# Splitting GpSimd's three steps on each attention weight unit into four instructions of 256 columns

## What was changed

`split` takes a number of parts. In both attentions it is called with four: the gain's multiplication, the cast and the subtraction are each four instructions of 256 columns, and the last of the four raises the semaphore. The other callers keep one part.

```diff
-            def split(slot, unit, free=None, g=None):
+            def split(slot, unit, free=None, g=None, parts=1):
+
+                w = 1024 // parts
+                cols = [slice(i * w, (i + 1) * w) for i in range(parts)]
 
                 pool.wait_ge(w_loaded[slot], 8 * (unit - slot) + 16)
...
-                    pool.tensor_tensor(v, v, par[:, c:c + n].unsqueeze(2).broadcast_to([P, n, width]),
-                                       ALU.mult).then_inc(w_gained, 1)
+                    m_ = n // parts
+                    for i in range(parts):
+                        ki = slice(i * m_, (i + 1) * m_)
+                        op = pool.tensor_tensor(
+                            v[:, ki, :], v[:, ki, :],
+                            par[:, c + i * m_:c + (i + 1) * m_].unsqueeze(2).broadcast_to([P, m_, width]), ALU.mult)
+                    op.then_inc(w_gained, 1)
                     pool.wait_ge(w_gained, order_no + 1)
...
-                pool.tensor_copy(w_hi[:, slot, :], w_raw[:, slot, :]).then_inc(w_hi_done, 1)
+                for cs in cols:
+                    op = pool.tensor_copy(w_hi[:, slot, cs], w_raw[:, slot, cs])
+                op.then_inc(w_hi_done, 1)
                 pool.wait_ge(w_hi_done, unit + 1)
-                pool.tensor_tensor(w_lo[:, slot, :], w_raw[:, slot, :], w_hi[:, slot, :].bitcast(F32),
-                                   ALU.subtract).then_inc(w_split, 1)
+                for cs in cols:
+                    op = pool.tensor_tensor(w_lo[:, slot, cs], w_raw[:, slot, cs], w_hi[:, slot, cs].bitcast(F32),
+                                            ALU.subtract)
+                op.then_inc(w_split, 1)
...
-                    split(u, u0 + u, before[u], g(u))
+                    split(u, u0 + u, before[u], g(u), 4)
...
-                    split(u % 2, u0 + u, (proj_done, ch + p.last_chunk[u - 2] + 1), g(u))
+                    split(u % 2, u0 + u, (proj_done, ch + p.last_chunk[u - 2] + 1), g(u), 4)
```

## The computation

```python
def mla_attention(h, w_down, g_q_lat, w_uq, g_kv_lat, w_ukv, w_o, cos, sin):
    ...
    q = (c_q @ w_uq).reshape(b, s, MLA_HEADS, MLA_NOPE + MLA_ROPE)
    ...
    kv = (c_kv @ w_ukv).reshape(b, s, MLA_HEADS, MLA_NOPE + MLA_V)
    ...
def shared_kv(x, g_kv, w_kv, cos, sin):
    kv = rmsnorm(x, g_kv) @ w_kv
    ...
def diff_attention(h, k, v, w_q, lam_params, g_subln, w_o, lambda_init, cos, sin):
    q = (h @ w_q).reshape(b, s, DIFF_HEADS, 2, DIFF_HEAD_DIM)
    ...
    def block(q_start, qb):
        sc = jnp.einsum('bqhcd,bkhcd->bchqk', qb.astype(jnp.float32), k32) * scale
        sc = jnp.where(chunk_causal_mask(q_start, s), sc, neg)
        p = jax.nn.softmax(sc, axis=-1)
        a = p[:, 0] - lam * p[:, 1]
        return jnp.einsum('bhqk,bkhd->bqhd', a, v32)
```

## Baseline

| what | before |
|---|---|
| median of 3 runs | 2577.45 us (2575.37 to 2578.84) |
| profiled execution | 2573.36 us, span 2571.6 us |
| PE busy | 2399.9 us (93%) |
| DVE busy | 1802.7 us (70%) |
| ACT busy | 913.9 us (36%) |
| POOL busy | 1503.7 us (58%) |
| PE busy, 112 to 404 us (first attention) | 279.83 of 292 us |
| PE busy, 1240 to 1690 us (most of the second) | 423.24 of 450 us |

### Its profile

The page is one execution under the profiler, slowest core; times in us unless marked ns, Lnnn a source line. Parts: engine busy times, 40 slices in busy tenths (PEclk is TensorE's granted clock), DMA queues, the critical chain, the costliest instruction groups (busy, mean ns, idle before and its releaser), DMA issues.

```text
span 2571.6 us, 31553 instructions
## 1 busy us (share of the span) xinstructions
PE 2399.9 (93%) x11916; PEld 1968.7 (77%) x11916; DVE 1802.7 (70%) x2043; ACT 913.9 (36%) x1553; POOL 1503.7 (58%) x1123
## 2 busy tenths in 40 slices
PE   7899999999999999996899999978999999999993
PEld 5688888778888888872678787857778888888882
DVE  3577773796777777778667767663797777767778
ACT  3344451451222222224356565662452222222222
POOL 2222114547999999975441323204637999999982
PEclk9899999999999999998999999989999999999996
DMA  4112234311111121123121212143311111112113
GB/s 156 54 58 74 83 110 173 131 58 50 49 50 50 58 65 50 50 82 121 45 66 34 74 42 74 42 164 137 133 58 58 50 50 50 50 50 66 58 39 126
DMA packets 51237, 191.98 MB, mean 75 GB/s; under 512 B 5904, under 2 KB 6416, under 8 KB 47376
## 3 DMA queue, kind: packets, MB, share of 16 engines
q1 hardware_dynamic: 39184, 148.92, 17.8%
q10 hardware_dynamic: 11904, 41.05, 4.2%
HBM read 146.43 MB, written 29.36 MB: 68 GB/s over the span
## 4 chain that ended last, share of the span: by engine, by line
PE 76%; DVE 14%; ACT 4%; issue 3%; POOL 1%; DMA 1%; SPq 1%; ACTq 0%; POOLq 0%; DVEq 0%
PE ps L1218 9%; PE ps L1219 9%; PE ps L1217 9%; PE ps L1244 6%; PE ps L1245 6%; PE ps L1246 6%; PE ps L1053 3%; PE ps L1025 3%; PE ps L1027 2%; PE ps L1026 2%; PE ps L1090 2%; PE ps L1070 2%; PE ps L1010 2%; PE ps L1145 1%; PE ps L1012 1%
## 5 line engine op out<-in xcount | busy, mean ns | idle before, releaser
L2091 DVE TENSOR_TENSOR a<-a,ps 128x1024 f32<-128x1024 f32 x336 | 408.8, 1218 | 206.6 <-PE ps L1246 194.7
L763 POOL CAST w_hi<-w_raw 128x1024 fp32r<-128x1024 f32 x78 | 89.7, 1150 | 690.8 <-PE ps L1012 236.6
L1244 PE MATMUL ps<-hid,ring 128*128 128x512 f32 x704 | 277.3, 394 | 18.8 <-DVE a L2091 15.3
L845 POOL TENSOR_TENSOR ring<-w_raw,ring 128x512 fp32r<-128x512 f32 x206 | 268.4, 1303 | 16.5
L1245 PE MATMUL ps<-hid,ring 128*128 128x512 f32 x704 | 275.9, 392 | 0.0
L1246 PE MATMUL ps<-hid,ring 128*128 128x512 f32 x704 | 275.7, 392 | 0.0
L1594 ACT ACTIVATE cy<-cx,cv 128x1024 f32<-128x1024 f32 x76 | 94.8, 1247 | 416.7 <-DVE cx L2062 415.4
L1217 PE MATMUL ps<-h,ring 128*128 128x512 f32 x608 | 236.5, 389 | 0.0
L1218 PE MATMUL ps<-h,ring 128*128 128x512 f32 x608 | 236.5, 389 | 0.0
L1219 PE MATMUL ps<-h,ring 128*128 128x512 f32 x608 | 236.5, 389 | 0.0
L843 POOL CAST ring<-w_raw 128x512 fp32r<-128x512 f32 x206 | 128.5, 624 | 122.0 <-PE ps L1172 53.4
(11 more groups left out here) (274 smaller groups left out, 6775.9 us busy)
## 6 DMA issues: line engine op xcount, KB each, us to landing
w_raw<-in_W SPq DMA_DIRECT2D x166, 512.0 KB, 3.4
raw_d<-in_W SPq DMA_DIRECT2D x44, 512.0 KB, 3.8
h<-o_dram ACTq DMA_DIRECT2D x2, 6144.0 KB, 19.9
x_dram<-x ACTq DMA_DIRECT2D x6, 2048.0 KB, 7.2
x<-x_dram SPq DMA_DIRECT2D x2, 4096.0 KB, 12.1
dsw<-draw SPq DMA_DIRECT2D x64, 128.0 KB, 2.3
o_dram<-most SPq DMA_DIRECT2D x6, 1024.0 KB, 4.8
o_dram<-dost SPq DMA_DIRECT2D x6, 1024.0 KB, 4.8
```

Of the source, the lines that this page charges most:

```text
L845: pool.tensor_tensor(lo, raw[name], hi.bitcast(F32), ALU.subtract).then_inc(item_ready, 1)
L1244: pe.matmul(out, wh, xh, start=True, stop=False)
L2091: dve.tensor_tensor(a[:, f, :], a[:, f, :], src, ALU.add).then_inc(acc_done, 1)
```

## Measured

Run time stayed within half a per cent, up by 0.36%.

| what | before | after |
|---|---|---|
| median | 2576.1 us (8 runs, 2571.66 to 2579.14) | 2584.18 us (8 runs, 2580.0 to 2586.37) |
| ratio | 1 | 1.0036, 95% interval 1.0026 to 1.0045 |
| span of the profiled execution | 2571.6 us | 2581.3 us |
| POOL busy | 1503.7 us | 1575.2 us |
| DVE busy | 1802.7 us | 1776.2 us |

What follows compares the result with a forecast made beforehand. TensorE was taken as busy 94 to 96% of both attentions, leaving only its few idle microseconds to win. Waiting won back, 9 to 10 us, against 4 to 5 us of lateness gave about 5 us gain: 2572 us, range 2561 to 2585.

Steps and rivals of the forecast that it cites:

- A VectorE instruction within SBUF waits until the running GpSimd instruction ends: Both attentions: `dost` took 0.43 us with GpSimd idle, 2.61 us behind a subtraction; with quarters a wait ends at most 0.7 us later.
- VectorE's waiting on the chain is 16 us: Chain of both attentions: about 12 us of waiting in the second, 4 us in the first; about 60% back, 9 to 10 us.
- A unit becomes ready about 0.7 us later: GpSimd's weight units: four quarters add about 0.4 us to a subtraction, some 0.3 us to a cast, more where VectorE slips in.
- This lateness costs 4 to 5 us: Both attentions: the subtraction stands on the chain itself a few times; later units at six or so places cost 4 to 5 us.
- The gain's multiplication runs ahead of the cast's wait: GpSimd's scaling of a unit in the attentions: it runs ahead of the cast's wait, so splitting it mostly costs nothing.
- The strongest way to the other side: Attentions: VectorE's turn after every quarter, units 2 us later, TensorE waiting at eight or so places: about 2585 us; slower's chance 0.25.

## Afterwards

### Why the prediction was wrong

The main cause: in the first attention GpSimd's cast and subtraction of a weight unit (128x1024, held in one of two slots) stand directly between TensorE's last use of a slot and its next use, and the kernel before had hardly any slack there. Doing each step in four quarters made each unit 0.99 us longer (3.89 to 4.88 us), units come in pairs so that the second is late by both, and TensorE's waits for the low parts, the first chunk's apart, grew from 1.4 to 10.0 us, with stretches at half clock behind the two longest. The first attention became 10.2 us longer (291.96 to 302.18 us), about as much as the whole kernel lost: TensorE stood idle 7.7 us more, and its matmuls took 2.5 us longer at the lower clock. With nothing split and four small writes to an unused tile in each unit of that attention, which made a unit 1.08 us longer, the stage became as long as with quarters in the first attention and none in the second (304.80 and 304.79 us), and both kernels were slower in the same ratio, 1.0057.

The predicted range, 2561 to 2585 us, holds the measured 2584.18 us, but by its upper end, which was there for another course than the one forecast: a gain of about 5 us was forecast, and about 9 us were lost. Point by point:

- *A VectorE instruction within SBUF waits until the running GpSimd instruction ends, and quarters shorten that.* Right. On the chain of the second attention the scaling `do` went from 2.50 to 0.48 us and the low part `dost` from 2.61 to 0.94 us. Over the kernel their means went from 697 to 620 ns and from 584 to 459 ns, and that of the scaling of `rec` by one column from 352 to 241 ns. The Trainium skill, page "SBUF — State Buffer", section "SBUF: two separate sides", says that a VectorE operation with two SBUF inputs and a GpSimd operation that reads SBUF exclude each other for the whole instruction. The trace agrees: before the change a `dost`, which reads two SBUF tiles, began 0.12 us behind a subtraction and ended 0.28 us after its end (1418.80 and 1418.52 us).
- *VectorE's waiting on the chain is 16 us, 4 of them in the first attention, and quarters give back 9 to 10 us of it.* Too much. In the first attention VectorE's scaling of `mprob` fell from 42.9 to 37.9 us, and no return of that shows: with the four writes, where it took 43.8 us, the stage was as long. In the second attention the gain's multiplication in four instructions was worth 3.6 us of time by itself. With all three steps in quarters in the second attention alone, TensorE's waits for VectorE there fell by 4.6 us, those for low parts of weights grew by 4.7 us, and the time came out even (ratio 0.9998).
- *A unit becomes ready about 0.7 us later, more with VectorE's turns.* The size was about right: undisturbed, the cast took 1.44 us in place of 1.04 us and the subtraction 2.8 us in place of 2.4 us, 0.8 us together, and a unit of the first attention took 0.99 us more in the mean.
- *This lateness costs 4 to 5 us, at six or so places in both attentions.* This step failed. It took the places from the chain of before, where the subtraction stood only a few times, and gave the others no cost. Before, TensorE's matmul began 0.14 to 0.25 us after the end of the subtraction at three places of the first attention that show no wait for it (185.05 and 185.19 us is one); where TensorE did wait, the gap was 0.15 us, so these places had 0.1 us of slack at most. The cost was 10.2 us in the first attention and some 4.7 us of waits in the second. The delays of a pair add up (7.54 us for a pair before, 10.35 us after), and the lower clock behind some of the waits, which the sum left out, costs again.
- *The gain's multiplication runs ahead of the cast's wait and mostly costs nothing.* Right: with it alone in four instructions, TensorE's waits for low parts in the second attention stayed at 1.4 and 3.7 us, and the kernel became 0.14% faster.
- *The strongest way to the other side: each unit 2 us late, TensorE waiting at eight or so places, 2585 us.* This is nearly the time that was measured, and in kind the way that was named (TensorE waits for units, little is won back). That the number fits is partly luck: a unit is late by 1 us and not by 2; the addition in pairs and the clock, which were not named, make up for it.

One thing stays open. The quarters in the first attention alone lost 14.7 us by their ratio, the whole change 9.3 us, and the quarters in the second alone nothing. GpSimd's units and TensorE's idle time in the first attention were the same in the first two; the stage was 2.6 us longer with the quarters there alone (304.79 and 302.18 us), all of it in slower matmuls. Besides, the traces of the kernel with these quarters and of the one with four writes are 9.4 and 8.0 us longer than that of the kernel before behind the first attention too, where their instructions are those of before; each was the slowest execution of its kernel. What makes these differences was not tried: of the loss of these two kernels the 12.8 us in the first attention are accounted for, the rest is not.

### What to carry to other kernels

A producer that hardly appears in the list of waits may be exactly on time: before making it longer, compare the end of its instruction with the start of its consumer, and count the places where the gap is smaller than what is added. Shorter GpSimd instructions do free VectorE, but here each further one cost 0.13 us; split those that run ahead of a wait, and leave whole the ones between a freed buffer and its next use. A cheap test of whether lateness is the cause is a delay of the same length on an unused tile.

### What the runs showed of the hardware that was not expected

- Little more lateness cost much more. With nothing split and three small writes put into each unit of the first attention, a unit took 0.76 us more and the attention 4.7 us more; with four writes it was 1.08 us and 12.8 us. Half of that step is TensorE's idle time (16.58 to 20.71 us), half the same 1716 matmuls at a lower clock (280.09 to 284.09 us): from 130 us to the end of the stage the granted clock was 1.00 throughout with three writes, and with four it fell behind three of the waits (to 0.83 in 180 to 190 us, for one).
- The lower clock came behind some single waits in a stretch where TensorE was otherwise busy: with the change, after a wait of 2.75 us, it was at 0.50 from 186.70 to 190.10 us. Behind a wait of 2.29 us in the same trace it stayed at 1.00.
- Each further GpSimd instruction of 128 x 256 cost, undisturbed, 0.13 us: four casts took 1.44 us against 1.04 us for the whole one, four subtractions 2.8 us against 2.4 us, three further instructions in either case.
